# Earlier modulation, operands stored by chunk, a reordered mixer, and the signal's outer tiles among the filter's stages

### What is the reference?

```python
def mlstm_chunkwise(q, k, v, i_pre, f_pre, state):      # per chunk, carry (C, n, m)
    ...
        s = jnp.einsum('bhtd,bhsd->bhts', qc, kc) * jnp.exp(dmat - m_t[..., None])
        num = jnp.einsum('bhts,bhsv->bhtv', s, vc) + w_inter[..., None] * jnp.einsum('bhtk,bhkv->bhtv', qc, C)
        den = jnp.sum(s, axis=-1) + w_inter * jnp.einsum('bhtk,bhk->bht', qc, n)
        h = num / jnp.maximum(jnp.abs(den), jnp.exp(-m_t))[..., None]
        ...
        C_new = wc[..., None, None] * C + jnp.einsum('bhs,bhsk,bhsv->bhkv', ws, kc, vc)

def mlstm_output(h, o, zm, mh_gain):
    h = h.transpose(0, 2, 1, 3) * jax.nn.sigmoid(o...)
    h = h * lax.rsqrt(jnp.mean(h * h, axis=-1, keepdims=True) + RMS_EPS)
    return h.reshape(bsz, L, nh * d) * mh_gain * jax.nn.silu(zm)

def implicit_filters(L, w1, b1, freq, w2, b2, w3):
    ...
    hdn = jnp.sin(f32(freq[0]) * (feats @ f32(w1) + f32(b1)))
    hdn = jnp.sin(f32(freq[1]) * (hdn @ f32(w2) + f32(b2)))
    filt = (hdn @ f32(w3)).reshape(L, HYENA_ORDER, D_HYENA)
    filt = filt * jnp.exp(-offset[:, None, None] * rates)
    return filt * lax.rsqrt(jnp.sum(filt * filt, axis=0, keepdims=True) + RMS_EPS)

def hyena_mixer(u_hy, zh, rows, conv_w, conv_b, filt, fbias):
    uv = short_conv(u_hy, conv_w, conv_b, rows)
    v, x1, x2 = jnp.split(uv, 3, axis=-1)
    z = x1 * fft_long_conv(v, filt[:, 0], fb[0])
    y = x2 * fft_long_conv(z, filt[:, 1], fb[1])
    return y * jax.nn.silu(zh)

def reference(x, c, ctx, c_ctx, w_mod, ...):
    # one layer: x 2048 x 1024, ctx 256 x 1024, w_mod 1024 x 3072, w_in 1024 x 4624, w_out 1024 x 1024
    shift_l, scale_l, gate_l = jnp.split(silu(c) @ w_mod + b_mod, 3, axis=-1)     # and _c from c_ctx
    hl = rms_norm(x, pre_gain) * (1.0 + scale_l) + shift_l                        # hc alike
    qk_l, v_l, o_l, zm_l, g_l, hy_l, zh_l = split_proj(hl @ w_in)
    ...
    hm_c, hm_l = mlstm_bidirectional(ctx_in, lat_in)       # 4 heads x 128, chunks, both directions
    m_l = mlstm_output(hm_l, o_l, zm_l, mh_gain)
    y_hy_l = hyena_mixer(hy_l, zh_l, rows, hy_conv_w, hy_conv_b, filt_l, filt_bias)
    y_l = jnp.concatenate([m_l, y_hy_l], axis=-1) @ w_out
    return x + gate_l * rms_norm(y_l, post_gain)
```

### Which lines change?

- Modulation: each of the eight pieces of `w_mod` has a buffer of its own (five of them lie in space that the modulated tokens take later), so all loads are issued at once; the conditioning vector has its own semaphore; the pieces are turned among the products; the first two slices of `w_in` are loaded and split earlier; the low parts of the first two token tiles move from GpSimd to VectorE; a projection tile no longer stands behind the turn of a later token tile.
- Layout of scratch: `k`, `q` and the convolution's output `y` are stored by chunk, so that the load of a chunk is contiguous in each partition; the stores write 512-byte pieces.
- Convolution: the first signal's outer tiles, rows and the next turn are issued among the stages of the first filter; square sums use another buffer.
- Mixer: the output weights are split one eighth at a time over ScalarE, VectorE and GpSimd; the first two steps use the `k` and `v` that the pass left on the chip; the output products of the convolution half are issued at the end of the step before, ahead of the next scores.

```diff
+        cvec_in = sem("cvec_in")
         small_loaded = sem("small_loaded")
-        mod_loaded = [sem(f"mod_loaded{i}") for i in range(3)]
+        mod_loaded = [sem(f"mod_loaded{c}") for c in range(N_MOD)]
...
+        def mod_weights(c):
+
+            return stage[:, c, :, :] if c < 3 else mods[:, c - 3, :, :]
...
-            sp.dma_start(cvec[:, :, :], d["cvec"]).then_inc(small_loaded, 16)
-            for c in range(3):
-                sp.dma_start(stage[:, c, :, :], d["w_mod"][c]).then_inc(mod_loaded[c], 16)
+            sp.dma_start(cvec[:, :, :], d["cvec"]).then_inc(cvec_in, 16)
+            for c in range(N_MOD):
+                sp.dma_start(mod_weights(c), d["w_mod"][c]).then_inc(mod_loaded[c], 16)
                 if c == 0:
                     load_x(0)
                     load_x(1)
-            for dst, src in ((bmod[:, :], d["bmod"]), (pgain[:, :], d["pgain"]),
-                             (gbias[:, :], d["gbias"]), (coef[:, :, :], d["coef"]), (ident[:, :], d["ident"])):
-                sp.dma_start(dst, src).then_inc(small_loaded, 16)
-            for c in range(3, N_MOD):
-                sp.wait_ge(mod_used, c - 2)
-                sp.dma_start(stage[:, c % 3, :, :], d["w_mod"][c]).then_inc(mod_loaded[c % 3], 16)
+                if c == 2:
+                    for dst, src in ((bmod[:, :], d["bmod"]), (pgain[:, :], d["pgain"]), (gbias[:, :], d["gbias"]),
+                                     (coef[:, :, :], d["coef"]), (ident[:, :], d["ident"])):
+                        sp.dma_start(dst, src).then_inc(small_loaded, 16)
+            for par in range(2):
+                sp.wait_ge(mod_used, par + 1)
+                sp.dma_start(stage[:, par, :, :], d["w_in"][par]).then_inc(w_loaded[par], 16)
             for j in range(2, 4):
                 sp.wait_ge(xt_ready, j - 1)
                 load_x(j)
-            sp.wait_ge(mod_used, 6)
+            sp.wait_ge(mod_used, 3)
             load_x(4)
-            sp.wait_ge(mod_used, 7)
-            sp.dma_start(stage[:, 0, :, :], d["w_in"][0]).then_inc(w_loaded[0], 16)
             load_x(5)
-            sp.wait_ge(mod_used, 8)
-            sp.dma_start(stage[:, 1, :, :], d["w_in"][1]).then_inc(w_loaded[1], 16)
...
+                src = res[slot][:, 0:width]
+                if len(dst.shape) == 3:
+                    src = src.rearrange("p (c t) -> p c t", t=P)
+                sp.dma_start(dst, src).then_inc(stored[slot], 16)
+
+            def by_chunk(dst, hd, t0, width):
+                return dst[t0 // P:(t0 + width) // P, :, hd, :].rearrange("c p t -> p c t")
...
-                    store(silu_done, n - 1, s["k"][m, :, t0:t0 + width], (n - 2) % 4, width)
+                    store(silu_done, n - 1, by_chunk(s["k"], m, t0, width), (n - 2) % 4, width)
...
-                    store(silu_done, K_TILES + m + 1, s["qhy"][2 * half + b, :, j * TILE:(j + 1) * TILE],
+                    store(silu_done, K_TILES + m + 1, by_chunk(s["q"], 2 * half + b, j * TILE, TILE),
...
+            def turn_mod(row):
+                pe.wait_ge(mod_rows, row + 1)
+                for i in range(4):
+                    mm = pe.transpose(psM[:, 4 * row + i, :], modrow[row % 2][:, i * P:(i + 1) * P], ident[0:2, 0:2])
+                mm.then_inc(mod_turned, 1)
+
             pe.wait_ge(svec_ready, 1)
             for c in range(N_MOD):
-                pe.wait_ge(mod_loaded[c % 3], 16 * (c // 3 + 1))
+                pe.wait_ge(mod_loaded[c], 16)
                 for k in range(KD):
                     mm = pe.matmul(bank[c // 2][0:2, c % 2 * SLOT:(c % 2 + 1) * SLOT], svec[:, k, :],
-                                   stage[:, c % 3, k, :], start=(k == 0), stop=(k == KD - 1))
+                                   mod_weights(c)[:, k, :], start=(k == 0), stop=(k == KD - 1))
                 mm.then_inc(mod_used, 1)
-                if c == 3:
-                    pe.wait_ge(small_loaded, 16 * 6)
+                if c == 1:
+                    pe.wait_ge(small_loaded, 16 * 5)
                     turn(0)
                     turn(1)
-            for m in range(2 * KD):
-                if m % 4 == 0:
-                    pe.wait_ge(mod_rows, m // 4 + 1)
-                mm = pe.transpose(psM[:, m, :], modrow[m // 4 % 2][:, m % 4 * P:(m % 4 + 1) * P], ident[0:2, 0:2])
-                if m % 4 == 3:
-                    mm.then_inc(mod_turned, 1)
+                if c in (2, 4, 6):
+                    turn_mod(c // 2 - 1)
+            turn_mod(3)
             turn(2)
             turn(3)
...
-                if n + 4 < NT:
-                    turn(n + 4)
                 m, t0, width = k_tile(n)
                 if n == 2:
                     weights(1)
@@ -474,6 +486,8 @@
                     pe.wait_ge(bank_free, n - 3)
                 pe.wait_ge(lo_ready, (t0 + width) // P)
                 channels_tile(n % 4, m // 2, m % 2 * P, t0, width)
+                if n + 4 < NT:
+                    turn(n + 4)
...
-            act.wait_ge(small_loaded, 16 * 6)
+            act.wait_ge(cvec_in, 16)
...
+            def take_mod(row):
+                act.wait_ge(mod_used, 2 * row + 2)
+                if row >= 2:
+                    act.wait_ge(mod_turned, row - 1)
+                act.copy(modrow[row % 2], bank[row][0:2, :]).then_inc(mod_rows, 1)
+
             square(0)
             square(1)
-            for c in range(4):
-                act.wait_ge(mod_used, 2 * c + 2)
-                if c >= 2:
-                    act.wait_ge(mod_turned, c - 1)
-                act.copy(modrow[c % 2], bank[c][0:2, :]).then_inc(mod_rows, 1)
+            take_mod(0)
+            take_mod(1)
+            split(0, 0, 1, None)
+            take_mod(2)
+            split(1, 1, 1, None)
             square(2)
             square(3)
+            take_mod(3)
             for j in range(2):
                 modulate(j)
                 high(j)
-                split(j, j, 1, None)
...
-            low(0)
-            low(1)
...
+            split(0, 0, None)
+            split(1, 1, None)
...
-            for j in range(2):
-                modulate(j)
-                normalise(j + 2)
-                split(j, j, None)
+            modulate(0)
+            modulate(1)
+            low(0)
+            low(1)
+            normalise(2)
+            normalise(3)
             modulate(2)
             normalise(4)
             modulate(3)
...
+        def kv_slot(n):
+
+            return (n + 1) % 2
+
+        def steps_in(n):
+            return 48 + 80 * (n // 2)
...
-                sp.dma_start(kq[:, slot], s["k"][:, :, bass.ts(c, P)].rearrange("h p t -> p h t"))\
-                  .then_inc(kv_in[slot], 16)
+                sp.dma_start(kq[:, slot], s["k"][c]).then_inc(kv_in[slot], 16)
...
+            sp.wait_ge(wo_low_m, HEADS)
+            sp.dma_start(stage_w, d["w_out"][:, KD // 2:KD]).then_inc(wo_in, 16)
+            for c in range(9, 13):
                 load_kv(c)
...
+            def load_first_q(n):
+
+                c = NT - 3 - n
+                sp.wait_ge(uf_ready, c + 1)
+                sp.wait_ge(ub_ready, backward_done(c))
+                sp.dma_start(qT[:, kv_slot(n)], s["q"][lat(n)]).then_inc(step_in[n % 2], 16)
+
+            def load_step(n):
+                b, t, slot = n % 2, lat(n), kv_slot(n)
+                sp.wait_ge(num_ready, n - 1)
+                sp.dma_start(kT[:, slot], s["k"][t + NT_CTX]).then_inc(step_in[b], 16)
+                sp.dma_start(qT[:, slot], s["q"][t]).then_inc(step_in[b], 16)
+                sp.dma_start(v1[:, slot, :, 0:DH], s["v"][t + NT_CTX].rearrange("p (h v) -> p h v", h=HEADS))\
+                  .then_inc(step_in[b], 16)
+                load_rows(n)
...
-            load_step(0)
+            load_yh(0)
+            load_rows(0)
+            load_kv(13)
+            load_kv(14)
             load_fin(0)
-            load_yh(0)
+            load_kv(15)
+            sp.dma_start(gate[:, :], spread(s["gate"][0])).then_inc(gate_in, 16)
+            load_kv(16)
+            load_rows(1)
+            load_kv(17)
+            load_first_q(1)
+            load_first_q(0)
+            load_fin(1)
+            load_yh(1)
             for n in range(NT_LAT + 2):
-                if n + 1 < NT_LAT:
+                if 0 < n < LAST:
                     load_step(n + 1)
...
+            def low_wo(k):
+                pool.wait_ge(wo_high, k + 1)
+                pool.tensor_tensor(w_lo[:, k, :], stage_w[:, k - HEADS, :], w_hi[:, k, :].bitcast(F32), ALU.subtract)\
+                    .then_inc(wo_low_h, 1)
+
+            for k in range(HEADS, KD):
+                low_wo(k)
...
+            def out_hyena(n):
+                pe.wait_ge(yh_lo, n + 1)
+                if n:
+                    pe.wait_ge(z_ready, 2 * n)
+                else:
+                    pe.wait_ge(wo_low_h, HEADS)
+                out_part(range(HEADS, KD)).then_inc(hy_summed, 1)
+
+            def out_mlstm(n):
+                pe.wait_ge(ym_lo, n + 1)
```

(201 more changed lines are left out.)

150 lines of the change are left out of this document (56 added, 94 removed).

### What did one profiled run look like?

How to read it: one execution, slowest core, us unless ns; L and a number is a source line. 1 busy time by engine, 2 the same in 40 slices (tenths; PEclk the granted TensorE clock), 3 DMA queues, 4 the chain that set the end, 5 groups by cost and what they waited for, 6 DMA issues and landing times. The chain is left out here.

```text
span 1718.6 us, 23543 instructions
## 1 busy us (share of the span) xinstructions
PE 1592.6 (93%) x8886; PEld 1371.4 (80%) x8886; DVE 739.3 (43%) x1123; ACT 670.4 (39%) x1364; POOL 299.4 (17%) x295
## 2 busy tenths in 40 slices
PE   6599999999999999999997899999998575999997
PEld 2588878888888888888886789899997465888886
DVE  0654420233333333010202667777755365676663
ACT  1785311333222222131111556555553344454451
POOL 0552000000000000000000021212121004655652
PEclk9799999999999999999998899999999787999999
DMA  6432431221122122121114644545351656666761
GB/s 246 156 118 72 151 126 45 84 74 73 68 73 73 73 73 98 50 98 49 44 49 166 179 116 128 146 99 172 93 148 32 211 157 184 179 190 178 212 181 56
DMA packets 134400, 202.77 MB, mean 118 GB/s; under 512 B 12620, under 2 KB 85506, under 8 KB 126887
## 3 DMA queue, kind: packets, MB, share of 16 engines
q1 hardware_dynamic: 134310, 201.57, 37.6%
HBM read 123.50 MB, written 52.86 MB: 103 GB/s over the span
## 5 line engine op out<-in xcount | busy, mean ns | idle before, releaser
L440 PE MATMUL bank<-h_hi,w_hi 128*128 128x512 f32 (+1 forms) x840 | 324.7, 387 | 0.0
L442 PE MATMUL bank<-h_hi,w_lo 128*128 128x512 f32 (+1 forms) x840 | 323.0, 385 | 0.0
L441 PE MATMUL bank<-h_lo,w_hi 128*128 128x512 f32 (+1 forms) x840 | 322.9, 384 | 0.0
L440 PEld LDWEIGHTS bank<-h_hi,w_hi 128*128 128x128 f32 x840 | 158.3, 188 | 31.1 <-issue 0.2
L441 PEld LDWEIGHTS bank<-h_lo,w_hi 128*128 128x128 f32 x840 | 158.3, 188 | 31.2 <-issue 0.2
L442 PEld LDWEIGHTS bank<-h_hi,w_lo 128*128 128x128 f32 x840 | 158.2, 188 | 31.2
L796 DVE SCALAR_TENSOR_TENSOR work<-work,coef 128x504 f32<-128x504 f32 (+1 forms) x84 | 61.3, 730 | 246.3 <-ACT work L596 246.3
L440 PE MATMUL bank<-w_hi,h_hi 128*128 128x512 f32 (+1 forms) x448 | 164.5, 367 | 0.0
L441 PE MATMUL bank<-w_lo,h_hi 128*128 128x512 f32 (+1 forms) x448 | 164.1, 366 | 0.0
L442 PE MATMUL bank<-w_hi,h_lo 128*128 128x512 f32 (+1 forms) x448 | 164.1, 366 | 0.0
L586 ACT ACTIVATE work<-bank 128x512 f32<-128x512 f32 (+1 forms) x72 | 40.4, 562 | 299.2 <-PE bank L442 299.1
(11 more groups left out here) (219 smaller groups left out, 2892.9 us busy)
## 6 DMA issues: line engine op xcount, KB each, us to landing
H<-spectrum SPq DMA_DIRECT2D x192, 128.0 KB, 2.4
stage<-in_w_in SPq DMA_DIRECT2D x18, 1024.0 KB, 5.6
s_qhy<-work SPq DMA_DIRECT2D x64, 256.0 KB, 2.2
stage<-in_w_mod SPq DMA_DIRECT2D x12, 1024.0 KB, 5.0
kq<-s_k SPq DMA_DIRECT2D x34, 256.0 KB, 4.5
v<-s_v SPq DMA_DIRECT2D x34, 256.0 KB, 5.2
xin<-s_qhy SPq DMA_DIRECT2D x8, 1024.0 KB, 5.4
mb<-s_rows SPq DMA_DIRECT2D x32, 256.0 KB, 5.8
```

What stands on the lines that cost most here:

```text
L440: pe.matmul(out, lhs[0], rhs[0], start=(k == 0), stop=False)
L441: pe.matmul(out, lhs[0], rhs[1], start=False, stop=False)
L442: return pe.matmul(out, lhs[1], rhs[0], start=False, stop=(k == KD - 1))
```

### How fast was the old version?

| what | value |
|---|---|
| time, median of 3 (lowest, highest) | 1721.96 us (1714.69, 1725.53) |
| the profiled execution: time, span | 1720.36 us, 1718.6 us |
| TensorE busy (matmul; weight load) | 1592.6 us, 93%; 1371.4 us, 80% |
| VectorE, ScalarE, GpSimd busy | 739.3, 670.4, 299.4 us |
| HBM read, written | 123.50 MB, 52.86 MB |
| DMA packets; of them under 2 KB | 134400; 85506 |
| `w_mod` pieces (1 MB), issue to landing | 5.0 us median |
| `k` and `v` loads of the pass over chunks (256 KB each) | 4.5 and 5.2 us median |
| granted TensorE clock, mean | 0.966 |

### Did it help?

The edit saved 1.5% of the run time.

The changed kernel takes 1694.67 us (median of 4, 1689.55 to 1698.63) against 1720.9 us before: ratio 0.9848, 95% interval 0.9805 to 0.9891, so 26 us less. The forecast was 40 us less (1681 us), with a range of 1660 to 1702. The profiled execution has a span of 1690.8 us, 27.8 less than the one before.

What follows compares the result with a forecast made beforehand. TensorE, busy 93% of the span, was taken to carry the kernel, with only gaps to close. Terms 19 + 6 + 6 + 13 = 44 us led from 1722 to 1678, taken as 1681 because some gaps only move; range 1660 to 1702.

Steps and rivals of the forecast that it cites:

- the change can only close gaps: Whole kernel: none of TensorE's products is removed, so any gain comes from closed gaps, 44 us in sum.
- The opening: Start to first projection tile: products start 9 us earlier, moved weight splits and unblocked first tile give 10 more; together 19 us.
- The convolution's opening: Waits of 4.88 and 4.14 us take in the signal's outer tiles (5.37 us), rows and turns; 6 of 9 us won.
- The pass over chunks: Mixer's pass, TensorE busy 52.85 of 80 us: smaller weight splits and 2 KB packets for k help close 6 us.
- The steps: Mixer's first steps, busy 17.26 of 36 us: 13 us of gaps close; later steps, 162.72 of 165 us busy, gain nothing.
- The way to slower: Convolution half's output products wait for the previous step's gating: 4 us in 16 steps, 64 lost, 1742 us; slower 0.03.

### Why was the prediction right in its direction and too large in its gain?

**The main cause.** The change took 26 us off 1721 us, because two of its parts shorten TensorE's way at the start of the program and in the mixer, mostly by closing gaps, and a third opens a gap in between. The early modulation alone, put on the kernel before, took 19.7 us off (1700.38 us); the new layout and mixer alone took 17.8 us off (1702.24 us). The third part, the signal's outer tiles among the filter's stages, costs time: with the convolution's opening alone put back to the old order, the changed kernel ran in 1684.31 us instead of 1694.67 us, and the stretch from the last projection product to the second unit's outer tiles fell from 101.31 to 92.91 us. By the traces 20.4 of the 27.8 us between the two spans are idle time of TensorE; the other 7.4 are busy time, with 8886 matmuls in both kernels. The forecast said that the change can only close gaps, and had no term for the clock.

**The opening: as forecast, 18.2 us against 19.** The forecast was that the products start near 6 us, since the vector waits for its own load alone; they start at 6.77 us. The first projection tile starts at 51.80 us instead of 68.28, and the projection, which behind it runs almost without a gap (1.6 us idle of 855; before, 4.1 of 857), ends 18.2 us sooner.

**The convolution's opening: this step failed.** The forecast counted the gaps of 4.88 and 4.14 us in front of the norm and the scaled filter as room for 5.37 us of outer tiles, with rows and turns, and 6 us won. But the stretch from the last projection product to the second unit's outer tiles grew by 6.9 us, from 94.37 to 101.31. The step took TensorE's work behind the gaps for the path, and it wasn't. With the rows and a turn 10 us of work moved ahead, and the gaps there shrank by 3.6 us. Three pieces show it, each read between the same two stages before and after:

- From the first in-time product to the filter's inner tiles: 29.2 us before (935.38 to 964.62), 35.4 after (916.61 to 951.96). Here the filter's chain sets the pace (squares, their sum, the norm, the root, the scaling, the copies), and the signal's copies on ScalarE and VectorE stand in between. The forecast had named these copies and put them at 3 of the 9 us of gaps; this piece grew by 6.1. VectorE's rows show the larger part, first before, then after:

```profile
944.80 3.63 DVE L2169 TENSOR_REDUCE sums<-Bf 128x128 f32<-128x2048 f32 x1 [0.47 <-ACT Bf L2066]
949.72 0.95 DVE L2174 RECIPROCAL total<-total 128x128 f32<-128x128 f32 x1 [1.28 <-ACT total L2071]
950.70 2.36 DVE L2181 TENSOR_TENSOR f<-f,total 128x1024 f32<-128x1024 f32 x2
```

```profile
925.83 0.89 DVE L2247 COPY B<-bank_h 128x384 f32<-128x384 f32 x1 [0.61 <-PE bank_h L1979]
927.13 0.82 DVE L2247 COPY B<-bank_h 128x384 f32<-128x384 f32 x1 [0.41 <-PE bank_h L1979]
927.79 3.68 DVE L2273 TENSOR_REDUCE sums<-Bf 128x128 f32<-128x2048 f32 x1
...
933.81 0.95 DVE L2278 RECIPROCAL total<-total 128x128 f32<-128x128 f32 x1 [0.99 <-ACT total L2164]
934.68 1.82 DVE L2242 COPY A<-bank_h 128x512 f32<-128x512 f32 x3
936.42 2.35 DVE L2285 TENSOR_TENSOR f<-f,total 128x1024 f32<-128x1024 f32 x2
```

Counted from the first in-time product, the sum of squares starts 1.8 us later, behind two copies of the signal's tiles, and the scaling 4.5 us later, behind three more.

- From the inner tiles to the next in-time products: 29.4 us before (964.62 to 994.02), 28.3 after (951.96 to 980.23). Nearly 10 us of TensorE's work left this piece (the outer tiles, the turn and the rows of the signal, which stood from 969.98 to 979.61), and it became 1.1 us shorter. The end is set by the DMA queue: 24 transfers of 0.69 us each spread the spectrum, behind them stands the load of the second group's constants, and behind that the split and the in-time products. Before, the signal's work covered this time; now TensorE waits 7.51 us in it. With that load issued ahead of the spread, and nothing else moved, the kernel ran in 1688.12 us, the wait of 10.4 us on ScalarE was gone, and this piece took 24.7 us (953.34 to 978.03). The first piece stayed at 35.2, so the new opening still won nothing: the whole stretch took 95.69 us, and with the old opening put back 92.91.
- From those in-time products to the second unit: 25.4 us before (994.02 to 1019.39), 27.9 after. The granted clock fell to 0.50, the lower of its two levels (1.2 GHz), behind the wait of 7.5 us, as two windows show, the first of the kernel after, the second of the kernel before, each over the first 4 us of the in-time products (the granted clock is the third number from the end):

```profile
980.20:984.20 4.00, 3.97 (x18) 3.97 (x19) 2.23 (x4) 1.58 (x4) 0.00 (x0) 0.50 0.02 6
```

```profile
994.00:998.00 4.00, 3.98 (x33) 3.98 (x34) 3.13 (x6) 0.45 (x1) 4.00 (x2) 1.00 0.01 4
```

In the same 4 us it made 18 products instead of 33. With the constants loaded first the wait was 1.49 us, the clock stayed at 1.00 in these 4 us, and this piece took 25.4 us again (978.03 to 1003.40).

**The rest of the convolution: 2.1 us lost, not forecast, and not by the change.** 1.7 of them are 16 turns near its end that took 3.65 us instead of 1.95, at a granted clock of 0.50 (1313.1 to 1316.7 us) against 1.00, behind a row of short waits for GpSimd's products. With only chunk loads moved in the mixer, and so with this same convolution, the turns took 1.95 us again; with the early modulation alone, and so with the old convolution, they took 3.33. From the second unit's outer tiles to its last product the convolution took 315.0 to 316.6 us in all five experiments, with either opening, against 315.7 before and 317.8 after. So the fall comes and goes with either convolution, and why it came in this execution is left open.

**The pass over chunks: 3.4 us against 6, and not by closed gaps; this step failed too.** From first to last product the pass took 72.22 us instead of 76.30, but TensorE's idle time in it grew, from 22.3 to 24.4 us. What fell is the busy time, from 54.0 us (344 matmuls) to 47.8 (346), at a granted clock of 0.86 instead of 0.79. The windows, before and then after, show the length, TensorE's busy time, and as third number from the end the clock:

```profile
1346.10:1422.40 76.30, 53.97 (x344) 50.34 (x344) 41.08 (x92) 34.88 (x86) 0.00 (x0) 0.79 0.60 181
```

```profile
1337.65:1409.87 72.22, 47.81 (x346) 43.52 (x347) 35.11 (x88) 35.63 (x93) 11.77 (x6) 0.86 0.73 235
```

The other runs agree: the old pass had 22.8 us of idle time with the early modulation alone (clock 0.84), the new one 24.7 to 25.4 us with the convolution's opening put back, with the constants loaded first, and with layout and mixer alone (clock 0.86 to 0.88). The smaller splits of the output weights do what they should: the two copies of 128x4096 (3.6 us each) are eight of 128x1024 (1.0 to 1.2 us each), and the waits for VectorE's state update are 1.72 us at most, where they reached 3.48. But the loads of k and v of chunk 9 stand behind the second half of the weights, which itself waits for the last split of the first half and is issued at 1370.20 us, and TensorE waits 10.84 us there. That the one long wait in place of many short ones is what raised the clock is not shown. With three more chunks loaded ahead of those weights the pass took 67.78 us, with 20.2 us of idle time.

The larger packets for k brought nothing that can be seen: over all its loads the median was 4.5 us from issue to landing with 512-byte packets and 4.5 with 2 KB (in the pass 3.5 and 3.8). The Trainium skill, "DMA: Bandwidth & Descriptors", section "Specifications", puts the smallest transfer for full rate at 512 bytes; the loads of k agree, with 4.5 us both times. The store of the convolution's output in 512-byte pieces takes 5.1 us instead of 3.9, in every run with these stores, so for it the pieces do matter, and the measurement decides.

**The steps: 15.3 us against 13, in part by luck.** From the pass's last product to the first turn of the heads 9.4 us were won, and 5.8 behind it. The first scores follow the pass at once (at 1409.71 us, with the last product of the pass just ending), where before they waited 6.97 us for the load of the rows `mb`; that load is now issued in the pass (1384.59 us), where before it stood behind those of k, q and v (1422.11 us). So what ended that wait last was the rows, and not k or v. The first 24 output products of the convolution's half, 5.9 us (1411.79 to 1417.67), now stand in what was a gap there, and no longer behind it. And the numerators of the first step took 3.65 us instead of 6.19, at a granted clock of 1.00 instead of 0.57. The forecast named only the operands on the chip for these steps. The steps behind are full in both kernels (162.72 and 164.66 of 165 us). The way to slower that the forecast named, 4 us of stall in each step, did not come: the gating came 0.78 us late in the first such step, 0.34 in the second, in time in the following ones, and 1.82 late in the last.

**The sum.** Forecast: 19 + 6 + 6 + 13 = 44, taken as 40. Traces: 18.2 - 6.9 - 2.1 + 3.4 + 15.3 = 27.9. Of the difference of 16, the sign of the convolution opening's term makes 13; the pass and the rest of the convolution make 5, the opening 1, and the steps give 2 back.

### What carries over to other kernels?

Filling a gap of TensorE is worth its while if TensorE's work is the path behind it. Here the path was a chain on other engines, and the work's own copies made it longer. Before moving work into a gap, look at what the work covered where it was: here 10 us of products hid 24 DMA issues and the load behind them, and once they were gone, the queue was the path. One engine issues its transfers in the order of its program, so put a load whose user comes next ahead of a long row of small transfers, or ahead of a load that has to wait. And look at the granted clock before counting a gain as a closed gap: in the pass over chunks the gain was busy time.

### What did the runs show of the hardware?

- Issuing was a cost of its own: 24 transfers of 128 KB took 16.56 us to issue from one queue (0.69 each), though one lands 2.4 us after its issue. The Trainium skill, "DMA: Bandwidth & Descriptors", section "Issuing engines are not separate DMA queues", calls the time to start a transfer usually small beside the transfer; here it is 0.69 us beside 2.4, 24 of them in a row set the end of a stage, and the measurement decides.
- A wait of 7.5 us cost 2.5 us more behind it, through the granted clock of 0.50 that followed; behind a wait of 1.49 us at the same place the clock was 1.00.
- Stores of 1 MB landed in 3.9 us in 8 KB pieces and in 5.1 us in 512-byte pieces.
